# Layer norms shifted by the mean of six tiles instead of centred by the mean of eight

**Trace summary.** How to read it: one execution, slowest core, us unless ns; L and a number is a source line. 1 busy time by engine, 2 the same in 40 slices (tenths; PEclk the granted TensorE clock), 3 DMA queues, 4 the chain that set the end, 5 groups by cost and what they waited for, 6 DMA issues and landing times.

```text
span 1766.4 us, 21272 instructions
## 1 busy us (share of the span) xinstructions
PE 1660.7 (94%) x8408; PEld 1344.1 (76%) x8408; DVE 1083.9 (61%) x1775; ACT 702.3 (40%) x1324; POOL 16.1 (1%) x24
## 2 busy tenths in 40 slices
PE   9899999999889999999999999999969899999994
PEld 7567778888678888888777788887857778888783
DVE  5689773557576555532378477756346847765734
ACT  4322442354352222322244466644124446663411
POOL 0000000000000000000000000000000000000000
PEclk9889999999999999999999999999979999999997
DMA  5311112222112222232212222222211222222211
GB/s 209 110 58 72 60 53 103 107 96 97 70 60 84 98 103 97 96 119 101 91 70 97 85 73 73 76 80 84 101 42 72 108 72 72 85 73 84 83 48 48
DMA packets 43826, 150.65 MB, mean 85 GB/s; under 512 B 4912, under 2 KB 7088, under 8 KB 43600
## 3 DMA queue, kind: packets, MB, share of 16 engines
q1 hardware_dynamic: 37584, 134.78, 20.3%
q0 software_dynamic: 2368, 8.46, 2.1%
q10 hardware_dynamic: 3776, 6.07, 1.0%
HBM read 145.55 MB, written 3.74 MB: 85 GB/s over the span
## 4 chain that ended last, share of the span: by engine, by line
PE 83%; DVE 13%; ACT 3%; issue 1%; DMA 0%; ACTq 0%; DVEq 0%
PE bank L254 23%; PE bank L257 22%; PE bank L259 22%; PE bank L298 12%; PE bank L302 3%; DVE WL L1194 2%; DVE SC L1329 2%; DVE T L1327 1%; DVE XS L1208 1%; DVE ACV L1208 1%; ACT WH L783 1%; DVE SUMS L1226 1%; DVE OL L1208 0%; DVE DTW L1648 0%; DVE G L1208 0%
## 5 line engine op out<-in xcount | busy, mean ns | idle before, releaser
L254 PE MATMUL bank<-AH,WH 128*128 128x512 f32 (+1 forms) x1368 | 552.3, 404 | 26.4 <-ACT AH L790 11.0
L257 PE MATMUL bank<-AH,WL 128*128 128x512 f32 (+1 forms) x1368 | 539.2, 394 | 0.0
L259 PE MATMUL bank<-AL,WH 128*128 128x512 f32 (+1 forms) x1368 | 514.3, 393 | 0.0
L1194 DVE TENSOR_TENSOR WL<-RAW,WH 128x1024 fp32r<-128x1024 f32 x252 | 306.7, 1220 | 186.8 <-ACT WH L783 186.8
L783 ACT ACTIVATE WH<-RAW 128x1024 fp32r<-128x1024 f32 x252 | 264.1, 1051 | 185.8 <-PE bank L254 185.6
L254 PEld LDWEIGHTS bank<-AH,WH 128*128 128x128 f32 (+1 forms) x1368 | 259.3, 190 | 92.7 <-ACT AH L790 13.9
L257 PEld LDWEIGHTS bank<-AH,WL 128*128 128x128 f32 (+1 forms) x1368 | 259.5, 190 | 56.8 <-issue 3.1
L259 PEld LDWEIGHTS bank<-AL,WH 128*128 128x128 f32 (+1 forms) x1368 | 258.3, 189 | 57.6
L254 PE MATMUL bank<-OH,WH 128*128 128x512 f32 x256 | 102.3, 400 | 8.3 <-DVE TCV L1208 3.8
L257 PE MATMUL bank<-OH,WL 128*128 128x512 f32 x256 | 100.7, 393 | 0.0
L259 PE MATMUL bank<-OL,WH 128*128 128x512 f32 x256 | 96.0, 396 | 0.0
(11 more groups left out here) (261 smaller groups left out, 2136.5 us busy)
## 6 DMA issues: line engine op xcount, KB each, us to landing
RAW<-ws_dram SPq DMA_DIRECT2D x252, 512.0 KB, 3.1
A<-decay_rows POOLq DMA_DIRECT2D x16, 512.0 KB, 5.8
out_dram<-X ACTq DMA_DIRECT2D x8, 256.0 KB, 2.1
X<-x_dram SPq DMA_DIRECT2D x7, 256.0 KB, 7.2
bias_rows<-ROW ACTq DMA_DIRECT2D x8, 192.0 KB, 1.9
STRIP<-bias_rows ACTq DMA_DIRECT2D x1, 1024.0 KB, 5.5
memX<-mem_dram ACTq DMA_DIRECT2D x1, 1024.0 KB, 6.3
CON<-con_dram SPq DMA_DIRECT2D x1, 680.0 KB, 9.7
```

What stands on the lines that cost most here:

```text
L254: w = e.matmul(o, wh, hi(k), start=k == 0, stop=False, skip_group_check=True)
L257: w = e.matmul(o, wl, hi(k), start=False, stop=False, skip_group_check=True)
L259: w = e.matmul(o, wh, lo(k), start=False, stop=k == nk - 1, skip_group_check=True)
L1194: e.tensor_tensor(m.WL[:, j, :], m.RAW[:, j, :], m.WH[:, j, :].bitcast(F32), ALU.subtract).then_inc(*s["unit_split"].add(u))
```

**Starting point.**

| what | before |
|---|---|
| time, median of 3 runs | 1766.73 us (1764.44 to 1769.45) |
| the profiled execution's own time | 1768.16 us |
| its span in the trace | 1766.4 us |
| TensorE products busy | 1660.7 us (94%) |
| VectorE busy | 1083.9 us (61%) |
| ScalarE busy | 702.3 us (40%) |
| mean granted TensorE clock | 0.967 |
| chain that ended last | PE 83%, DVE 13%, ACT 3%, issue 1% |

**Task.**

```python
def layer_norm(x, g, bias):
    xf = x.astype(jnp.float32)
    mu = jnp.mean(xf, axis=-1, keepdims=True)
    var = jnp.mean(jnp.square(xf - mu), axis=-1, keepdims=True)
    return ((xf - mu) * lax.rsqrt(var + LN_EPS) * g + bias).astype(x.dtype)

def hybrid_layer(x, w_in, conv_w, conv_b, dt_bias, a_log, d_skip, ssm_norm_w, sinks, w_out, ln_g, ln_b):
    ...
    out = jnp.einsum("ble,ed->bld", jnp.concatenate([attn, ssm], axis=-1), w_out)
    return layer_norm(DEEPNORM_ALPHA * x + out, ln_g, ln_b)

def second_block(x, ...):
    h = x
    for i in range(DEPTH_2):          # DEPTH_2 = 2
        h = hybrid_layer(h, w_in[i], ...)
    return h
```

**Change tried.** The first six tiles of a layer's output are centred early by their own mean (the shift), which one product with ones gives while TensorE works at z6. ALPHA times x of z6 and z7 is made short by the same shift, so that adding their product finishes them. The six shifted tiles sum to zero over their features, so only z6's sum, and the squares of seven tiles, are taken inside z7's product, by the narrow form of product (one column of ones per 128 tokens), and those of z7 behind it. The variance and the rest of the mean are worked out on 128 by 4 values; two rows are spread, the root into bank 6 and rest times root into bank 7. VectorE multiplies by the one and subtracts the other, both read from PSUM, and takes the low part of a tile after the next tile's difference. Gain and bias move to ScalarE; the output is stored from SyncE's queue.

```diff
--- before.py
+++ after.py
@@ -211,6 +211,10 @@
         if u == RING - 1:
             e.dma_start(m.CON[:, :], m.ins["con"]).then_inc(*s["con"].add())
             e.dma_start(m.LPARS[:, :, :], m.ins["lpar"]).then_inc(*s["lpar"].add())
+    for k in range(KD):
+        e.wait_ge(*s["copied"]("ln", 1, k))
+        e.dma_start(m.out[:, k, :], m.X[:, k, :]).then_inc(*s["stored"].add(k))
+    e.wait_ge(*s["stored"](KD - 1))
 
 
 def gpsimd_program(e, m, s):
@@ -320,6 +324,38 @@
             w = mm(psum[6][:, q * P:(q + 1) * P], m.ST[:, c + q:c + q + 1].to_broadcast([P, P]), m.IDENT, q == 0, True)
         w.then_inc(*s["spread"].add(key))
         emptied[6] = s["updated"]("x", key, KD - 1) if key in ("out", "memout", "down") else s["rstd"](key)
+
+    def shifted_total(L, k):
+
+        e.wait_ge(*s["updated"]("z", L, k))
+        first = k == KD - 2
+        if first:
+            free(6)
+        for q in range(NT):
+            w = mm(psum[6][:, q:q + 1], m.X[:, k, q * P:(q + 1) * P], m.ONEC, first and q == 0, not first)
+        if first:
+            e.wait_ge(*s["summed"](("ln", L), k))
+            free(7)
+            src = m.SUMS
+        else:
+            w.then_inc(*s["total"].add("rest", L))
+            emptied[6] = s["step"](("ln", L), "rest")
+            e.wait_ge(*s["squared"](("ln", L), k))
+            src = m.SQ[:, k % 2, :]
+        for q in range(NT):
+            w = mm(psum[7][:, q:q + 1], src[:, q * P:(q + 1) * P], m.ONEC, first and q == 0, not first)
+        if not first:
+            w.then_inc(*s["total"].add(("ln", L)))
+            emptied[7] = s["step"](("ln", L), "v")
+
+    def shifted_spread(L):
+        for b, c, made in ((6, 44, "root"), (7, 60, "offset")):
+            e.wait_ge(*s["step"](("ln", L), made))
+            free(b)
+            for q in range(NT):
+                w = mm(psum[b][:, q * P:(q + 1) * P], m.ST[:, c + q:c + q + 1].to_broadcast([P, P]), m.IDENT, q == 0, True)
+            w.then_inc(*s["spread"].add(("ln", L), b))
+            emptied[b] = s["step"]("offset", L, KD - 1)
 
 
 
@@ -757,16 +793,25 @@
         two_tiles(range(3, KD))
         spread(("ssm", L, 1), 0)
         two_tiles(range(KD, 2 * KD))
-        for j in range(2, KD):
+        for j in range(2, KD - 2):
             dense(O_hi, O_lo, 2 * KD, ("z", L, j), "updated")
-        e.wait_ge(*s["summed"]("z", L, KD - 2))
-        free(6)
-        mm(psum[6][:, :], m.CON[:, C_ONE:C_ONE + P], m.SUMS[:, :], True, False)
-        e.wait_ge(*s["updated"]("z", L, KD - 1))
-        mm(psum[6][:, :], m.CON[:, C_ONE:C_ONE + P], m.X[:, KD - 1, :], False, True).then_inc(*s["total"].add("mean", L))
-        emptied[6] = s["rstd"]("mean", L)
-        total(("ln", L))
-        spread(("ln", L), 1)
+
+        def shift():
+            e.wait_ge(*s["summed"]("z", L, KD - 3))
+            free(6)
+            mm(psum[6][:, :], m.CON[:, C_ONE:C_ONE + P], m.SUMS[:, :], True, True).then_inc(*s["total"].add("shift", L))
+            emptied[6] = s["rstd"]("shift", L)
+
+        for j, at, between in ((KD - 2, 4, shift), (KD - 1, 2 * KD - 4, lambda: shifted_total(L, KD - 2))):
+            key = ("z", L, j)
+            b = m.bank[key] = next_bank()
+            free(b)
+            product(psum[b][:, :], O_hi, O_lo, 2 * KD, key, ks=range(at), more=True)
+            between()
+            product(psum[b][:, :], O_hi, O_lo, 2 * KD, key, ks=range(at, 2 * KD))
+            emptied[b] = s["updated"](*key)
+        shifted_total(L, KD - 1)
+        shifted_spread(L)
         place["tile"] += place["tile"] % 2
     return place["block"] // BLOCKS
 
@@ -1165,21 +1210,24 @@
         rstd(("ssm", L, 1), 0)
         for k in range(KD + 4, 2 * KD):
             out_hi(k)
-        feed(m.unit["z", L, KD - 1] + 3)
-        e.wait_ge(*s["total"]("mean", L))
-        copy(m.RSTD[:, 0, :], m.psum[6][:, :], "rstd", "mean", L, scale=1.0 / D)
+        last = m.unit["z", L, KD - 3]
+        feed(last + 3)
+        e.wait_ge(*s["total"]("shift", L))
+        copy(m.RSTD[:, 0, :], m.psum[6][:, :], "rstd", "shift", L, scale=1.0 / ((KD - 2) * P))
+        feed(last + 4)
         for k in range(KD):
-            e.wait_ge(*s["step"]("centred", L, k))
+            e.wait_ge(*s["updated"]("z", L, k) if k > KD - 3 else s["step"]("centred", L, k))
             square(("ln", L), k, m.X[:, k, :])
-        rstd(("ln", L), 1)
+            if k in (1, 5, 6):
+                feed(last + {1: 5, 5: 6, 6: 7}[k])
         for k in range(KD):
-            e.wait_ge(*s["updated"]("x", ("ln", L), k))
+            e.wait_ge(*s["step"]("offset", L, k))
+            e.activation(m.X[:, k, :], m.X[:, k, :], ACT.Identity, scale=m.LP[:, L_LNG + k:L_LNG + k + 1],
+                         bias=m.LP[:, L_LNB + k:L_LNB + k + 1]).then_inc(*s["copied"].add("ln", L, k))
             if L == 0:
+                e.wait_ge(*s["copied"]("ln", L, k))
                 copy(m.AH[:, k, :], m.X[:, k, :], "hi", "layer", 1, k)
                 feed_group(m.unit["z", 0, KD - 1] + 1, k)
-            else:
-                e.dma_start(m.out[:, k, :], m.X[:, k, :]).then_inc(*s["stored"].add(k))
-    e.wait_ge(*s["stored"](KD - 1))
 
 
 def vector_program(e, m, s, n_units):
@@ -1231,6 +1279,9 @@
         e.wait_ge(*s["total"](key))
         e.tensor_scalar(v, m.psum[7][:, 0:nt], scale, eps, ALU.mult, ALU.add).then_inc(*step(key, "v"))
         after(key, "v")
+        root(key, v, r, t, u)
+
+    def root(key, v, r, t, u):
         e.tensor_scalar(r.bitcast(I32), v.bitcast(I32), -0.5, 1597463007.0, ALU.mult, ALU.add).then_inc(
             *step(key, "guess"))
         after(key, "guess")
@@ -1867,35 +1918,66 @@
         for k in range(4, KD):
             gain(k, 0)
             out_lo(KD + k)
-        for j in range(KD):
+        for j in range(KD - 2):
             if j > 1:
                 feed(m.unit["z", L, j] + 3)
             else:
                 feed(m.unit["z", L, 0] + 3 + j)
             e.wait_ge(*s["tile"]("z", L, j))
             stt(m.X[:, j, :], m.X[:, j, :], ALPHA, bank("z", L, j), ALU.mult, ALU.add).then_inc(*s["updated"].add("z", L, j))
-            if 0 < j < KD - 1:
+            if j:
                 e.wait_ge(*s["updated"]("z", L, j))
                 if j > 1:
                     e.wait_ge(*s["summed"]("z", L, j - 1))
                 e.tensor_tensor(m.SUMS[:, :], m.X[:, 0, :] if j == 1 else m.SUMS[:, :], m.X[:, j, :], ALU.add).then_inc(
                     *s["summed"].add("z", L, j))
-        e.wait_ge(*s["rstd"]("mean", L))
-        for j in range(KD):
+
+        last = m.unit["z", L, KD - 3]
+        e.wait_ge(*s["rstd"]("shift", L))
+        for j in (KD - 2, KD - 1):
+            stt(m.X[:, j, :], m.X[:, j, :], ALPHA, R0, ALU.mult, ALU.subtract).then_inc(*step("short", L, j))
+        feed(last + 4)
+        for j in range(KD - 2):
             e.tensor_tensor(m.X[:, j, :], m.X[:, j, :], R0, ALU.subtract).then_inc(*step("centred", L, j))
             if j > 1:
                 add_square(("ln", L), j - 1)
-        inverse_root(("ln", L), 1, EPS2)
-        e.wait_ge(*s["rstd"](("ln", L)))
-        for j in range(KD):
-            x = m.X[:, j, :]
-            e.tensor_tensor(x, x, R1, ALU.mult).then_inc(*step("even", L, j))
-            after("even", L, j)
-            e.tensor_scalar(x, x, LP[:, L_LNG + j:L_LNG + j + 1], LP[:, L_LNB + j:L_LNB + j + 1], ALU.mult,
-                            ALU.add).then_inc(*s["updated"].add("x", ("ln", L), j))
-            if L == 0:
-                low(m.AL[:, j, :], x, m.AH[:, j, :], "layer", 1, j)
-                feed_group(m.unit["z", 0, KD - 1] + 1, j)
+        feed(last + 5)
+        for j in (KD - 2, KD - 1):
+            e.wait_ge(*s["tile"]("z", L, j))
+            after("short", L, j)
+            e.tensor_tensor(m.X[:, j, :], m.X[:, j, :], bank("z", L, j), ALU.add).then_inc(*s["updated"].add("z", L, j))
+            if j == KD - 2:
+                add_square(("ln", L), j - 1)
+                feed(last + 6)
+                add_square(("ln", L), j)
+                feed(last + 7)
+        key = ("ln", L)
+        v, r, t, u, d, dr = (ST[:, c:c + NT] for c in (32, 44, 40, 52, 56, 60))
+        e.wait_ge(*s["total"]("rest", L))
+        e.tensor_scalar(d, m.psum[6][:, 0:NT], 1.0 / D, None, ALU.mult, ALU.bypass).then_inc(*step(key, "rest"))
+        after(key, "rest")
+        e.tensor_tensor(t, d, d, ALU.mult).then_inc(*step(key, "rest squared"))
+        after(key, "rest squared")
+        e.tensor_scalar(t, t, -EPS2, None, ALU.add, ALU.bypass).then_inc(*step(key, "less eps"))
+        e.wait_ge(*s["total"](key))
+        after(key, "less eps")
+        stt(v, m.psum[7][:, 0:NT], 1.0 / D, t, ALU.mult, ALU.subtract).then_inc(*step(key, "v"))
+        after(key, "v")
+        root(key, v, r, t, u)
+        after(key, "root")
+        e.tensor_tensor(dr, d, r, ALU.mult).then_inc(*step(key, "offset"))
+        e.wait_ge(*s["spread"](key, 6))
+        for j in range(KD + 1):
+            if j < KD:
```

(9 more changed lines are left out.)

**Predicted.** The serial layer norm behind z7, when nothing else fills TensorE, was taken as the bound. Savings of 9.1 and 7.8 us, less 4.7 per layer, net 4.4 and 3.1: 7.5 us, giving 1759.0 us (8 in 10: 1756.0 to 1762.5).

**Effect.** New time over old: 0.9899, so faster.

The changed kernel takes 1748.62 us, median of 4 runs (1747.55 to 1751.82), against 1767.83 us (1764.44 to 1769.45) for the kernel before in the same comparison. The ratio is 0.9899 with a 95% interval of 0.9886 to 0.9912: 1.0% faster, about 18 us by the ratio. I had forecast 7.5 us. The profiled execution took 1747.55 us, its span is 1746.0 us.

What follows compares the result with a forecast made beforehand.

Steps and rivals of the forecast that it cites:

- The chain: Serial layer norm behind z7: predicted to fall to 12.7 us in layer 0 (9.1 less) and 23.5 in layer 1 (7.8 less).
- The small steps: Small steps of the norm behind z7, counted at 2.05 us.
- the pace of 1.32 per tile at the end: End of layer 1: seven more tiles at about 1.33 us each, two VectorE passes, overlapped.
- the 2.1 from the last pass to the end of the span: The store at the end of layer 1, behind the last write of x, counted at 2.1 us.
- the price of a narrow product: Sums of one tile's features and squares, behind z7 and again inside z6 and z7: 2 x 1.84 us each.
- Two sets and the shift inside the products of z6 and z7: TensorE's added work there: shift about 1.0 us plus two narrow sums, 2 x 1.84, together 4.7 us per layer.
- the two spreads: Two spreads in the chain behind z7, counted at 2 x 2.08 us.
- The clock itself: Start of layer 1: shorter gaps may start TensorE at a higher clock, worth up to about 2 us, little counted.
- the 21.8 us that I had for layer 0: Layer norm chain before the change, from the end of z7 (1297.84) to layer 1's first product (1319.68).
- Where I expected no wait: Inside z6 and z7: ScalarE and VectorE have some 20 us of product time to centre, square and feed.
- The way to the slower side: Narrow products inside z7 wait for centring behind weight feeds, about 5 us per layer; kernel takes 1769 us.
- the gain-and-bias pass: ScalarE passes in the chain: two at 0.63 us in layer 0, one at 0.65 in layer 1.

**Why the kernel gained more than twice what was predicted.**

**The main cause.** Centring and squaring of the tiles no longer stand between the last product of a layer and what follows. Putting the shift, the centring and the sums back behind the last product, with all the rest of the change kept, made the kernel 26.2 us slower (1774.82 against 1748.62 us). That is more than the whole gain, because the changed norm has more narrow products and spreads in line than the old one once nothing hides them. In the trace, VectorE's addition of the last tile is followed by the first product of layer 1 after 10.97 us, against 21.64 before, and in layer 1 by the end of the kernel after 21.51 us, against 31.34.

**The chain was counted rightly.** I listed what stays behind the last product (addition, one tile's sums, small steps, two spreads, the passes to the end) at 12.7 us in layer 0 and 23.5 in layer 1. They are 11.0 and 21.5. The small steps (2.0), the pace of 1.32 per tile at the end and the 2.1 from the last pass to the end of the span came as forecast.

**The step that failed is the price of a narrow product.** I took 1.84 us for a set of eight (records; four products) from the kernel before. There the set follows 9.4 us of waiting, and its rows show a granted clock of 0.50; from start to start a set takes 1.73 us even there. In the changed kernel the sets inside the products stand at 1.00 and those behind the addition at 0.90 to 1.00, and they cost 0.81 to 0.91 us from start to start. Two sets and the shift inside the products of z6 and z7 cost 2.6 us per layer (0.89 and 1.70), not 4.7: 4.2 us in all. The two sets behind the addition were dearer in my list by the same price: they take 2.1 us together, 1.6 less. With the two spreads (3.78 us, not 4.16) they account for the 1.7 us in layer 0 and the 2.0 in layer 1 by which the chains came out shorter than listed. By the formula of the Trainium skill, page "TensorE: Matmul & The Clock Gate", section "LDWEIGHTS (loading the stationary operand)", loading 128 columns of weights takes an estimated 107 ns. The trace agrees at the full clock (1.70 us for sixteen narrow products with a load each) and has about twice that, 0.22 us each, at half clock (1.73 us for eight), which that formula leaves out.

**The clock itself was named and then not counted.** I said that TensorE might start layer 1 at a higher clock, worth up to 2 us. In the changed kernel's profile the first feature tile takes 2.85 us at a clock of 1.00, against 5.14 before. It is not certain in each execution: with the low part in its turn, the same code up to that point, it took 4.23 us. Keeping TensorE busy with products of constants in the 9.4 us wait of the kernel before, and changing nothing else, made it 4.2 us faster (1762.98 against 1767.21 us): 1.65 us per layer in the narrow products and 0.7 at the start of layer 1. The Trainium skill, page "TensorE: Matmul & The Clock Gate", section "What's actually happening", says that the gate is set by how busy TensorE has recently been. The run with products in the wait agrees (1.00 behind them, 0.50 without them); the last section tells of a stretch that was busy throughout and still lost the clock.

**The sum again.** Forecast 7.5; plus 4.2 inside the products, 1.6 and 2.0 in the chains (the 21.8 us that I had for layer 0 began 0.2 us ahead of the addition), 2.3 at the start of layer 1: 17.6 us. The timed ratio gives 17.9 (15.6 to 20.2). The spans of the two profiled executions differ by 20.4; the remaining 2.8 us lie in stretches that the change does not touch. Scatter of single executions is of that size there: the addition of z7 in layer 0, less what each kernel adds before it, came between 1296.5 and 1299.3 us in six profiled kernels, in no order that follows the edits. What makes it scatter stays open.

**Where I expected no wait, there was none.** The squares and weight feeds were done before TensorE came to the sums in z7; TensorE waits 0.8 us for the addition, 2.0 for the root and 2.4 for the first high part, as counted. The way to the slower side that I had named (sums waiting inside z7) did not happen.

**ScalarE's pass was undersized, harmlessly.** I gave the gain-and-bias pass 0.63 us like a copy; it takes 0.81. The Trainium skill, page "ScalarE: Activation LUTs", section "What ACT_TABLE_LOAD costs", says that each per-partition pointer operand lengthens a pass by some 93 ns; with two of them the trace agrees (0.63 to 0.81). It cost 0.2 us per layer in the chain.

**What the order of the low part is for.** My sum has nothing for the rest of the first group of layer 1. TensorE paces it before and after, at 2.72 us per feature tile, but I did not ask what it would cost with gain and bias on ScalarE and the old order. With the low part taken right behind its own tile the kernel took 1756.49 us, 7.9 us more: VectorE then needs 3.56 us per tile, 1.5 of them waiting for ScalarE. The order does not bring the gain; it keeps the move of gain and bias to ScalarE from taking 7 to 8 us of it. The end of the norm alone (gain and bias on ScalarE, the new order, stores from the other queue), put into the kernel before, was worth 3.6 us by the medians and 2.7 by the ratio (0.9 to 4.4).

**What to carry to other kernels.**

When a price is taken from a row, read the granted clock of that row too: a TensorE product taken from behind a long wait can be twice as dear as the same product placed inside a busy stream, and moving it there gains the difference besides the wait. Statistics of a norm can be taken for all but the last tiles while the last tiles are still being multiplied, with a shift that need not be the true mean. And when a pass moves to another engine in a loop where two engines hand tiles to each other, look at whether the first one still has other work to do while it waits.

**What the runs showed of the hardware that was not expected.**

The clock fell behind a long run of narrow products (one column each), although TensorE was never idle. With 1.70 us of them inside z7 the products behind went on at 0.39 to 0.40 us. With 3.49 us of them, each issued twice, the granted clock fell from 1.00 to 0.50 about 1.5 us later in layer 0, in the midst of ordinary products of 0.63 us, and stayed at 1.00 in layer 1. Issuing them twice cost 7.2 us by the medians; of the 6.3 us that the trace accounts for, 2.8 are in products that had not been changed, 1.26 of them right behind the run. One place of one trace shows this, so how often it happens stays open, and that the narrow products are its cause is likely but not shown. The other 1.5 us are at the start of layer 1, where the clock differs between executions also without them (2.85 us in the changed kernel, 4.23 us with the low part in its turn).
